# Two groups of five bias-table stores, issued in the mixer in place of the feed-forward

## What was changed

The five stores that belong to one group of 20 tables are issued behind other loads. Before, they follow the loads of units 12, 15, 18, 21 and 24 of the feed-forwards s = 0 and s = 3; after, those of units 3, 4, 5, 6 and 7 of the mixers s = 1 and s = 4. Which tables a store repeats, its size and its queue stay the same, and so does everything else.

```diff
@@ -539,10 +539,10 @@
                     load(m)
                 if what == "unit" and k == 10 and s < 12:
                     load_gain(s)
-                if what == "unit" and s in (0, 3) and k in (12, 15, 18, 21, 24):
-                    if s == 0 and k == 12:
+                if what == "unit" and s in (1, 4) and k in (3, 4, 5, 6, 7):
+                    if s == 1 and k == 3:
                         sp.wait_ge(tables_stored.sem, 64)
-                    first_table = 20 * (s // 3) + 4 * (k // 3 - 4)
+                    first_table = 20 * (s // 3) + 4 * (3, 4, 5, 6, 7).index(k)
                     sp.dma_start(table_store[first_table:first_table + 4],
                                  tables[first_table:first_table + 4].unsqueeze(1).to_broadcast([4, P, TAB])
                                  ).then_inc(table_stored.sem, 16)
```

## The computation

```python
for l in range(DEPTH):                                   # then second_block, with its own mixer
    mod = (c_act @ w_ada[l] + b_ada[l]).reshape(B, N_MOD, D_MODEL)
    h = modulate(rms_norm(x, norm_gain[l, 0]), mod[:, 0], mod[:, 1])
    x = x + 0.5 * mod[:, 2][:, None, :] * swiglu(h, ffn_w_gate[l, 0], ffn_w_up[l, 0], ffn_w_down[l, 0])
    h = modulate(rms_norm(x, norm_gain[l, 1]), mod[:, 3], mod[:, 4])
    x = x + mod[:, 5][:, None, :] * hybrid_mixer(h, w_in[l], qk_gain[l], rel_bias[l], ...)
    h = modulate(rms_norm(x, norm_gain[l, 2]), mod[:, 6], mod[:, 7])
    x = x + 0.5 * mod[:, 8][:, None, :] * swiglu(h, ffn_w_gate[l, 1], ffn_w_up[l, 1], ffn_w_down[l, 1])
# in the mixer's attention:
logits = jnp.einsum('bnqhd,bnkhd->bhnqk', qc, kb)
bias = rel_bias[:, rel_idx].astype(jnp.float32)          # rel_idx: clipped distance
```

## Baseline

| what | value |
|---|---|
| time, median of 3 (lowest to highest) | 2671.52 us (2671.09 to 2672.11) |
| the profiled execution | 2675.03 us, its span 2673.2 us |
| TensorE matmuls | 2637.4 us busy, 99% of the span |
| VectorE, ScalarE | 1988.3 us (74%), 1302.3 us (49%) |
| SyncE's queue of transfers (q1) | 620.78 MB, 67.7% of 16 engines' span |
| weight loads of 1024 KB, median to landing | 4.9 to 6.9 us |
| stores `table_store<-tables` | 10 of 768 KB, issued from 88.8 to 780.4 us |
| reads `bias_t<-table_store` | 32, issued from 348.9 to 2424.9 us |

### Profiler output for the unedited kernel

One profiled execution on the slowest core, in us unless ns is written; L12 is line 12 of the kernel. 1 busy time (PEld: TensorE's weight loads), 2 busy tenths in 40 slices (PEclk: granted clock), 3 DMA queues, 4 the chain that ended last, 5 costly groups with the idle time before them and its releaser, 6 DMA issues.

```text
span 2673.2 us, 34176 instructions
## 1 busy us (share of the span) xinstructions
PE 2637.4 (99%) x13939; PEld 2215.9 (83%) x13939; DVE 1988.3 (74%) x2258; ACT 1302.3 (49%) x1458; POOL 0.8 (0%) x6
## 2 busy tenths in 40 slices
PE   7999999999999999999999999999999999999998
PEld 4878877888888887888888899888888889997887
DVE  6767888777768888867777858677777785767744
ACT  3444566444444556544544534564454454446443
POOL 0000000000000000000000000000000000000000
PEclk9999999999999999999999999999999999999999
DMA  7886864777677774677677767548768768674752
GB/s 283 301 288 222 303 211 172 240 262 257 241 282 267 276 247 163 203 273 272 227 256 265 252 214 259 192 148 275 268 206 277 279 215 267 229 236 134 242 198 88
DMA packets 324644, 634.21 MB, mean 237 GB/s; under 512 B 12419, under 2 KB 92483, under 8 KB 324489
## 3 DMA queue, kind: packets, MB, share of 16 engines
q1 hardware_dynamic: 311952, 620.78, 67.7%
q10 hardware_dynamic: 12536, 11.25, 1.5%
HBM read 630.88 MB, written 8.97 MB: 239 GB/s over the span
## 4 chain that ended last, share of the span: by engine, by line
PE 91%; DVE 4%; DMA 3%; issue 1%; ACT 1%; SPq 0%; ACTq 0%; DVEq 0%
PE bank L1515 20%; PE bank L1517 19%; PE bank L1516 19%; PE acc L1515 8%; PE acc L1517 8%; PE acc L1516 8%; DMA raw<-in_ffn_up_all 2%; PE bank L1639 1%; DVE w_both L1006 1%; PE bank L1576 1%; PE bank L1810 1%; DVE softmax L1217 1%; ACT w_both L578 1%; DVE ada_sum L1040 1%; DMA raw<-in_ffn_gate_all 1%
## 5 line engine op out<-in xcount | busy, mean ns | idle before, releaser
L1006 DVE TENSOR_TENSOR w_both<-raw,w_both 128x2048 fp32r<-128x2048 f32 x412 | 941.9, 2289 | 457.9 <-ACT w_both L578 457.5
L578 ACT ACTIVATE w_both<-raw 128x2048 fp32r<-128x2048 f32 x412 | 786.5, 1912 | 535.1 <-PE bank L1517 319.9
L1515 PE MATMUL bank<-w_both,h 128*128 128x512 f32 (+1 forms) x2016 | 773.1, 384 | 6.5 <-DVE y L1150 5.0
L1517 PE MATMUL bank<-w_both,h 128*128 128x512 f32 (+1 forms) x2016 | 759.2, 377 | 0.0
L1516 PE MATMUL bank<-w_both,h 128*128 128x512 f32 (+1 forms) x2016 | 758.3, 376 | 0.0
L1515 PEld LDWEIGHTS bank<-w_both,h 128*128 128x128 f32 x2016 | 379.9, 188 | 78.6 <-DVE y L1150 6.0
L1517 PEld LDWEIGHTS bank<-w_both,h 128*128 128x128 f32 x2016 | 379.7, 188 | 70.8
L1516 PEld LDWEIGHTS bank<-w_both,h 128*128 128x128 f32 x2016 | 380.3, 189 | 66.6 <-issue 1.0
L1040 DVE SCALAR_TENSOR_TENSOR ada_sum<-raw,c_act,ada_sum 128x512 f32<-128x512 f32 x476 | 357.4, 751 | 14.1
L1515 PE MATMUL acc<-w_both,y 128*128 128x512 f32 x896 | 353.7, 395 | 0.0
L1517 PE MATMUL acc<-w_both,y 128*128 128x512 f32 x896 | 349.5, 390 | 0.0
(11 more groups left out here) (215 smaller groups left out, 2356.8 us busy)
## 6 DMA issues: line engine op xcount, KB each, us to landing
raw<-in_w_ada_all SPq DMA_DIRECT2D x136, 1024.0 KB, 5.2
raw<-in_w_in SPq DMA_DIRECT2D x128, 1024.0 KB, 5.4
raw<-in_ffn_gate_all SPq DMA_DIRECT2D x88, 1024.0 KB, 5.2
raw<-in_ffn_up_all SPq DMA_DIRECT2D x88, 1024.0 KB, 5.5
raw<-in_ffn_down_all SPq DMA_DIRECT2D x88, 1024.0 KB, 5.0
raw<-in_w_branch SPq DMA_DIRECT2D x12, 1024.0 KB, 6.9
first_w<-in_w_ada_all SPq DMA_DIRECT2D x8, 1024.0 KB, 14.6
raw<-in_w_out SPq DMA_DIRECT2D x8, 1024.0 KB, 4.9
```

Of the source, the lines that this page charges most:

```text
L578: activate(halves_of[n][0], src, ACT.Copy).then_inc(high_ready.sem, 1)
L1006: tensor(halves_of[n][1], raw_of("unit", s, k, 0)[0], halves_of[n][0].bitcast(F32), ALU.subtract).then_inc(low_ready.sem, 1)
L1515: mm(dst, a_h, b_h, start=start, stop=False, skip_group_check=True)
L1517: return mm(dst, a_l, b_h, start=False, stop=True, skip_group_check=True)
```

## On the chip

The kernel now needs 0.96% more time.

The change made the kernel slower: 2697.86 us (2697.65 to 2698.30) against 2671.79 us (2671.09 to 2672.11), a ratio of 1.0096 with a 95% interval of 1.0085 to 1.0108, or 26.1 us more. The span of the profiled execution grew from 2673.2 to 2696.2 us. (The profiled execution before took 2675.03 us, about 3 us over its median, so the two traces differ by 23.0 us only.)

What follows compares the result with a forecast made beforehand. TensorE was taken to bound the kernel almost everywhere, at 99% of the span. Closing both feed-forward holes, 2.61 + 0.73 = 3.3 us, took 2671.5 to 2668.2 us, with a range of 2664.0 to 2673.5.

Steps and rivals of the forecast that it cites:

- Both holes of the feed-forwards close, 2.61 + 0.73 us.: TensorE's idle time at 160 to 180 and 780 to 800 us was to vanish with the stores moved, gaining 3.3 us.
- One store is 2.2 to 2.8 us of transfers.: Each 768 KB store was estimated at 2.8 us at the first hole's 280 GB/s, or 2.2 us at 357 GB/s.
- Four buffers of raw weights and four slots of split weights lie between a late load and TensorE, so the last two stores are absorbed.: Last two stores, beside loads issued from 259.63 us at a DMA share of 1.04: absorbed, or about a microsecond given back.
- the low DMA share of the mixer's opening (0.41): In the mixer's opening DMA engines are busy 0.41 of the time and TensorE is full, so first stores should be hidden.
- The way to the other side that was named: Each mixer's last two stores meet the saturated stretch, TensorE waits: 8.8 us less 3.3 gained, 2677.0 us; slower had chance 0.09.

## Afterwards

### Why the prediction was wrong

The main cause: each of the ten stores runs on four of the 16 DMA engines, and the last two of each mixer stand just ahead of the weight loads of units 7 and 8, which TensorE needs almost at once. With these two alone in the mixers the kernel took 2697.47 us, 25.5 over before; with the same five stores at the same place but spread over all engines it took 2671.88, equal to before (2671.94).

- **"Both holes of the feed-forwards close, 2.61 + 0.73 us."** Right by the traces. After the change TensorE was busy for 20.00 of 20 us from 160 to 180 and waited nowhere in the second feed-forward; the kernel gained 3.0 us up to the first mixer, and 1.0 us between the first mixer's opening and the second's. In the whole time such a gain is at the limit of what was measured: with only the first three stores in the mixer, where none hurts, the kernel took 2669.43 us, a ratio of 0.9992 (0.9982 to 1.0001). The holes were read in an execution of 2675.03 us and taken off a median of 2671.5; that an execution at the median has them in full isn't shown.

- **"One store is 2.2 to 2.8 us of transfers."** Wrong, and the step that failed first. The estimate divided 768 KB by the rate of all engines, 280 to 357 GB/s. The stores ran at 101 GB/s with a DMA share of 0.26, an estimated 7.8 us each. The reason is in the shape: the source is four tables, each repeated 128 times by a step of zero, so its outermost dimension is 4. With the 128 repeats outermost the stretches at 0.26 vanished and the loss with them. The trace of the kernel before had the sign already, in the feed-forward right where the slow loads were:

```profile
148.00:152.00 4.00, 4.00 (x19) 3.29 (x19) 4.00 (x4) 1.46 (x1) 0.00 (x0) 1.00 0.26 101
...
168.00:172.00 4.00, 1.39 (x7) 0.83 (x5) 3.89 (x7) 2.55 (x3) 0.00 (x0) 1.00 0.26 101
```

 The second line is the feed-forward's hole itself: 1.39 of 4 us busy, while 101 GB/s trickle in. The slices of 20 us that the prediction read, 0.75 and 280 GB/s, had averaged a full stretch and this one.

 The Trainium skill states the rule for this, in "DMA: Bandwidth & Descriptors", section "Why a DMA increments its semaphore by 16 and not by 1": a transfer is given the largest number of engines up to 16 that divides the slowest dimension of both of its access patterns, which is 4 for this store and 16 with the repeats outermost. This case's traces agree, with four landing records and a share of 0.26 for a store before the shape was turned, and 16 records and no stretch at 0.26 after; which four engines they were isn't shown by any run.

- **"Four buffers of raw weights and four slots of split weights lie between a late load and TensorE, so the last two stores are absorbed."** Wrong at this place, and the second step that failed: there was hardly a stock of loaded units here. The kernel before shows it: ScalarE stood waiting 5.05, 1.85 and 3.05 us for the loads of this very stretch, and ahead of it the DMA engines did nothing:

```profile
255.00:259.60 4.60, 4.60 (x22) 3.78 (x22) 2.29 (x2) 2.77 (x3) 0.00 (x0) 1.00 0.00 0
```

 The queue was waiting for a buffer to come free (from 205 to 300 us its weight loads waited 51.8 us for VectorE's splits); when one did, its load was soon needed. For the first stores the prediction took the low DMA share of the mixer's opening (0.41) for room, and that was right: stores behind units 3, 4 and 5 cost nothing (2669.43 us). A single store behind unit 6 or behind unit 7 of each mixer cost 14.4 or 12.3 us.

- **The way to the other side that was named**, that TensorE waits the last two stores out, was the one that came, but at 2.2 us per store it was priced at 8.8 us for both mixers, to 2677.0 us, where 25.5 us were lost. With one late store in each mixer the kernel lost 12.3 to 14.4 us; in the mixers' openings each store cost 5.6 to 7.2 us.

- **What was left out: the clock.** The holes are 9.0 us in the first mixer, but its opening cost 13.9. After each hole TensorE worked on at a granted clock of 0.50 for a while, the lower of its levels (1.2 of 2.4 GHz): the eight matmuls behind the second hole took 3.51 us, against 1.73 before the change. The prediction counted only the waits.

 The Trainium skill, "TensorE: Matmul & The Clock Gate", section "Part 1: The HAM clock gate (the "warmup" mystery)", says that half rate is the default and that activity lifts it; this case agrees, with 0.50 from 276 to 280 us, behind a hole, and 1.00 again from 284 to 288.

### What to carry to other kernels

Before a transfer is moved in a shared queue, look at its own rate and share in stretches as short as the transfer: here a plateau at a quarter of the DMA share was a transfer on a quarter of the engines, and it cost the loads behind it by those engines' time, not by its bytes over the full rate. A low DMA share is room only if the loads' consumer isn't waiting for them a moment later. Turning the shape, with the 128 repeats outermost, took the loss away at no cost that the runs resolve, and the place in the queue then made a difference of 2.0 us (2671.88 against 2669.86).

### What the runs showed of the hardware

- The engines of a transfer each ran at the same rate, few or many: 101 GB/s over four engines, 399 GB/s over 16, both some 25 GB/s for one engine.
- A store on four engines held the issuing queue too: the issue of a row of 2 KB took 8.22 us behind it, and 0.95 us behind the spread one at the same place.
- Two late loads in a row did not share one wait. In the first mixer one late store alone cost 7.1 or 5.6 us, and both together 14.0: TensorE caught up nothing between them.
- Each of the two holes of 4.6 and 4.4 us in TensorE's work in the first mixer was followed by stretches at a lower granted clock (0.50 and 0.57), so together they cost about half as much again as their own length (13.9 us for 9.0 us of holes).
